# Router products placed inside a later output projection, the last tile's norm on VectorE, and head turns issued ahead of scores

## The chip, the core and the metric

One NeuronCore of a Trainium2 chip runs the whole program in one launch. The metric is the device time of that launch in microseconds; where several runs are given it is their median. The traces come from the hardware profiler. TensorE is PE in the rows (PEld is its weight load), VectorE is DVE, ScalarE is ACT, GpSimd is POOL, SyncE is SP.

## What is computed

The program is one layer of a diffusion backbone over 1024 latent tokens with 256 context tokens. The parts that matter here are grouped-query attention, the output projection with its LayerNorm, and the routing of the mixture of experts:

```python
q_l, k_l, v_l = gqa_heads(gq_l, gk_l, gv_l, q_norm_g, k_norm_g, rope_g)      # 8 heads, 2 key-value heads, 64 wide
yb_l = merge_heads(gqa_attend(q_l, concat([k_c, k_l]), concat([v_c, v_l])))  # softmax(q k^T) v
out_l = concat([ya_l, yb_l, yc_l], axis=-1) @ w_out                          # 1024 x 1024
x = layer_norm(alpha * x + g1 * out_l, ln1_g, ln1_b)
h = x * (1.0 + sc2) + sh2
probs = softmax(h @ router_w)                                                # 16 experts, then top-2 by group
```

Everything is float32; large products are split into a high and a low part and made of three products each.

## The kernel before

The program is a chain of blocks, each with one instruction list for each engine, joined by semaphores. In every list the order is written out by hand, and an engine works through its list in that order; a wait holds all that stands behind it on that engine. Two blocks are touched.

**The attention block** walks through 48 units `n`; a unit is 256 queries of one head. Units 0 to 31 (below `DU`) are the eight grouped-query heads, four units each; the rest are differential heads. A unit has five steps `j`. In each step TensorE transposes 256 columns of softmax weights (`turn_weights`, L1124) into one of two PSUM banks that serve in turn as slots (`bank(slot)`); ACT or DVE copies them out (L901, L1018), and a slot can be written again only when the slot two before it has been read (`slot_wait`). Between these steps stand the scores of the next unit (`score`, L1104 and L1105): in a grouped-query unit all of the first tile's at step 0, the large part of the second tile's at step 2 and the small part at step 3. When a tile's scores are complete, DVE takes the row maximum (`maximum`, L983), and ACT the exponentials (L877 for 256 keys, L885 for 1024, each followed by a row that reads its accumulated sum). The queries and keys of a coming head are prepared by *turns*: GpSimd repeats them (`repeat`, L801), TensorE transposes them into a slot (`turn`, L1085), ACT writes the high part (`turn_hi`, L862), DVE the low part (`turn_lo`, L977 for queries and L972 for keys), and only then the slot is free. `HOST_STEPS` says at which steps of the running head the turns of the next stand. During the grouped-query heads there are 27: 19 at step 2, 3 at step 0 (in units 24, 25 and 26) and 5 at step 4. In a step TensorE issues first the scores, then the turns, then the weights; DVE takes first the maximum, then the turn's low part; ACT has the turn's high part first in its step. At step 3 the output of the unit before is turned back (`turn_back`, L1145) ahead of the small score part.

**The output block** goes over eight tiles `t` of 128 tokens. On TensorE: `turn_y(t+1)` (six transposes, L1454), `project(t)` (two halves of 24 products each into PSUM banks 2 and 3, L1466), `turn_h(t-1)` (eight transposes of the modulated tile, L1474), `route(t-1)` (router products of 16 columns, L1481). `route` waits for ACT's copy of the transposed tile (`h_copy`, L1285). The next `project` waits until DVE has made both L1323 (projection times gate, out of PSUM) and L1326 (plus the residual), told by the semaphore `y_ev`. DVE goes on with the norm (L1330 to L1336) and the gain (L1340); GpSimd adds the bias (L1265) and multiplies by the modulation (L1270); DVE adds the shift (`shift_h`, L1310), after which `turn_h` may run. GpSimd also makes the low part of two of the eight slices that the projection reads (`ya_part`, L1254). After the eight tiles follows the routing, from L1351 on, and then the experts.

Of the kernel before, what the change touches and what calls it, by code (L numbers as in the profile page):

```python
# [14 lines left out]
ALU = mybir.AluOpType  # L15
# [56 lines left out]
def build(nc, A, out):  # L72
# [11 lines left out]
    with ExitStack() as whole:  # L84
# [611 lines left out]
        def ended_at(n, j):  # L696

            return [t for t, part in scores_at(n, j) if part]
# [237 lines left out]
        def _(dve):  # L936
# [28 lines left out]
            def turn_lo(r):  # L965
                x, slot = turns[r], slot_turn[r]
                cols = slice(x.t0 * P, (x.t0 + x.nt) * P)
                dve.wait_ge(a2["hi_d"], r + 1)
                if x.is_k:
                    rows = slice(64, 128) if x.kind is gqa else slice(32, 64)  # L970
                    hi_part = dst = KB[rows, x.slot, cols]
                    dve.tensor_tensor(dst, ps[rows, bank(slot), 0:x.nt * P], hi_part.bitcast(F32), ALU.subtract).then_inc(a2["dve_free"], 1)  # L972
                else:
                    rows = slice(0, 128) if x.kind is gqa else slice(64, 96)
                    hi_part = QB[rows, x.slot, cols]
                    dst = QB[rows, x.slot + 1, cols] if x.kind is gqa else hi_part
                    dve.scalar_tensor_tensor(out=dst, in0=ps[rows, bank(slot), 0:x.nt * P], scalar=x.kind.scale, in1=hi_part.bitcast(F32),  # L977
                                             op0=ALU.mult, op1=ALU.subtract).then_inc(a2["dve_free"], 1)
# [25 lines left out]
            def squares(n):  # L1004

                at = (n // 4 - GH) * ST + 2 * (n % 4)
                dve.wait_ge(a2["sq_d"], n - DU + 1)
                dve.tensor_reduce(rst[:, 0, at:at + 2], sq[:, n % 2, :, :], AX.X, ALU.add).then_inc(a2["ssq_d"], 1)
# [15 lines left out]
            for n in range(UNITS):  # L1024
                for j in range(NSTEP):
                    if j == 3 and n:
                        output(n - 1)
                    if j == 2 and n >= DU + 2:
                        squares(n - 2)
                    for t in ended_at(n, j):  # L1030
                        maximum(t)
                    if j in (1, 3) and n + 1 >= DU and n + 1 < UNITS:
                        ratio(n + 1, j // 2)
                    for r in turns_at(n, j):
                        turn_lo(r)
                    for r in row_parts_at(n, j):
                        row_parts(r)
                    for r in row_sums_at(n, j):
                        row(r)
                    step_by_dve(n, j)  # L1040
# [15 lines left out]
        def _(pe):  # L1056
# [95 lines left out]
            for n in range(UNITS):  # L1152
                for j in range(NSTEP):
                    if j == 3 and n:
                        turn_back(n - 1)
                    for t, part in scores_at(n, j):
                        score(t, part)
                    for r in turns_at(n, j):
                        turn(r)
                    for r in row_parts_at(n, j):  # L1160
                        row_part(r)
                    for r in row_sums_at(n, j):
                        row_sum(r)
                    turn_weights(n, j)
                    if j == 1 and n:
                        values(NSTEP * n - 2)
                        values(NSTEP * n - 1)
                    if j == 4:
                        for i in range(3):
                            values(NSTEP * n + i)  # L1170
# [40 lines left out]
        p3.close()  # L1211

        a3 = {n: sem(n) for n in (
            "c3_in", "pad_out", "xt0", "xt1", "yt_mm", "yt_hi", "yt_lo", "ya_lo", "y_mm", "y_ev", "ln_sq", "ln_rt", "x1g", "x1_done",
            "h_mul", "h_done", "x1_out0", "x1_out1", "h_out0", "h_out1", "ht_mm", "ht_cp", "lg_mm", "sm_in",
            "sm_ex", "mask_d", "cnt_mm", "z_in", "pos_d", "tokb_d", "gateb_d", "slot_mm")}
        block = blk.enter_context(nc.Block())
# [27 lines left out]
        @block.gpsimd  # L1245
        def _(pool):
            pool.memset(zeros[:, :], 0.0).then_inc(a3["z_in"], 1)

            def ya_part(t):

                pool.wait_ge(a3["yt_hi"], t + 1)
                if t >= 2:
                    pool.wait_ge(a3["y_mm"], t - 1)
                pool.tensor_tensor(yTl[:, t % 2, 0:LF, :], ya[:, :, t * P:(t + 1) * P], yTh[:, t % 2, 0:LF, :].bitcast(F32), ALU.subtract)\  # L1254
                    .then_inc(a3["ya_lo"], 1)

            ya_part(0)
            for t in range(ST):
                if t + 1 < ST:
                    ya_part(t + 1)  # L1260

                pool.wait_ge(a3["x1g"], t + 1)
                if t == 0:
                    pool.wait_ge(a3["c3_in"], 16 * 7)
                pool.tensor_tensor(x1[:, t % 2, :], x1[:, t % 2, :], ln1[:, 1, :], ALU.add).then_inc(a3["x1_done"], 1)  # L1265
                pool.wait_ge(a3["x1_done"], t + 1)
                if t >= 2:
                    pool.wait_ge(a3[f"h_out{t % 2}"], 16 * (t // 2))
                    pool.wait_ge(a3["ht_mm"], t - 1)
                pool.tensor_tensor(hh[:, t % 2, :], x1[:, t % 2, :], mrow[:, 2, :], ALU.mult).then_inc(a3["h_mul"], 1)  # L1270
# [29 lines left out]
        def _(dve):  # L1300
# [7 lines left out]
            def shift_h(t):  # L1308
                dve.wait_ge(a3["h_mul"], t + 1)
                dve.tensor_tensor(hh[:, t % 2, :], hh[:, t % 2, :], mrow[:, 1, :], ALU.add).then_inc(a3["h_done"], 1)  # L1310

            lo_part(0)
            for t in range(ST):
                if t + 1 < ST:
                    lo_part(t + 1)
                if t:
                    shift_h(t - 1)
                s_ = st3[:, t % 2, :]

                dve.wait_ge(a3["y_mm"], t + 1)  # L1320
                if t == 0:
                    dve.wait_ge(a3["c3_in"], 16 * 7)
                ch.link(dve.tensor_tensor(res[:, :].rearrange("p (a b) -> p a b", a=2), ps[:, 2:4, :],  # L1323
                                          mrow[:, 0, :].rearrange("p (a b) -> p a b", a=2), ALU.mult))
                dve.wait_ge(a3[f"xt{t % 2}"], 16 * (t // 2 + 1))
                dve.scalar_tensor_tensor(out=res[:, :], in0=xt[:, t % 2, :], scalar=ALPHA, in1=res[:, :], op0=ALU.mult, op1=ALU.add)\  # L1326
                    .then_inc(a3["y_ev"], 1)
                dve.wait_ge(a3["y_ev"], t + 1)
                for b in range(2):
                    ins = dve.bn_stats(s_[:, 6 * b:6 * b + 6], res[:, b * 512:(b + 1) * 512])  # L1330
                ch.link(ins)
                ch.link(dve.bn_aggr(s_[:, 12:14], s_[:, 0:12]))
                dve.tensor_scalar(s_[:, 13:14], s_[:, 13:14], EPS, None, ALU.add).then_inc(a3["ln_sq"], 1)
                dve.wait_ge(a3["ln_rt"], t + 1)
                ch.link(dve.reciprocal(s_[:, 15:16], s_[:, 14:15]))
                ch.link(dve.tensor_scalar(res[:, :], res[:, :], s_[:, 12:13], s_[:, 15:16], ALU.subtract, ALU.mult))  # L1336
                if t >= 2:
                    dve.wait_ge(a3[f"x1_out{t % 2}"], 16 * (t // 2))
                    dve.wait_ge(a3["h_mul"], t - 1)
                dve.tensor_tensor(x1[:, t % 2, :], res[:, :], ln1[:, 0, :], ALU.mult).then_inc(a3["x1g"], 1)  # L1340
                dve.wait_ge(a3["x1g"], t + 1)
            shift_h(ST - 1)


# [104 lines left out]
        def _(pe):  # L1449
# [7 lines left out]
            def project(t):  # L1457
                pe.wait_ge(a3["yt_lo"], t + 1)
                pe.wait_ge(a3["ya_lo"], t + 1)
                if t:  # L1460
                    pe.wait_ge(a3["y_ev"], t)
                for b in range(2):
                    cols = slice(b * 512, (b + 1) * 512)
                    for k in range(KD):
                        for j, (x, y) in enumerate(((yTh, woh), (yTl, woh), (yTh, wol))):
                            mm = pe.matmul(ps[:, 2 + b, :], x[:, t % 2, k, :], y[:, k, cols], start=(k == 0 and j == 0), stop=(k == KD - 1 and j == 2))  # L1466
                mm.then_inc(a3["y_mm"], 1)
# [17 lines left out]
            for t in range(ST):  # L1485
                if t + 1 < ST:
                    turn_y(t + 1)
                project(t)
                if t:
                    turn_h(t - 1)  # L1490
                    route(t - 1)
            turn_h(ST - 1)
            route(ST - 1)

# [480 lines left out]
```

## Time and profile before

| | us |
|---|---|
| median of 3 runs (1551.57 to 1554.47) | 1551.96 |
| the profiled execution | 1550.55 |
| its span, first to last instruction | 1548.7 |
| TensorE products busy over the span | 1276.4 |
| VectorE / ScalarE / GpSimd busy | 927.0 / 749.8 / 361.5 |
| mean granted TensorE clock, share of full | 0.919 |
| grouped-query heads, 310 to 622: length, TensorE busy | 312.00, 273.05 |
| one tile of the output block, 963.33 to 980.48: length, TensorE busy | 17.15, 16.04 |

In a timeline row stand the start in us from the span's start, the time from the first start to the last end of the merged instructions, engine, line, operation, output and inputs, partitions by elements, and the count; in brackets the idle time of the engine just before and what ended it. Matmuls are pipelined, so successive starts, not durations, tell how long a stream of them takes.

### The profile page before, as it was taken

The numbers are of one execution on the slowest core, as the hardware profiler recorded it, in microseconds if no ns is written. First come the engines' busy times: TensorE is split into PE (matmuls) and PEld (weight loads), VectorE is DVE, ScalarE is ACT, GpSimd is POOL, SyncE is SP. The second block draws the span as 40 slices with busy tenths as digits, with TensorE's granted clock in tenths as the row PEclk, the third lists the DMA queues.
The fourth block names the chain that finished last, engine by engine and source line by source line (L and its number), as shares of the span: only waits on it lengthen the run. The fifth ranks groups of instructions, "written<-read, shape, count | busy, mean of one in ns | idle before, by whom it ended". The sixth has DMA issues, their size and how long they took to land. (4 is left out here: it accounts for less than half of the span.)

```text
span 1548.7 us, 21334 instructions
## 1 busy us (share of the span) xinstructions
PE 1276.4 (82%) x6616; PEld 953.2 (62%) x6616; DVE 927.0 (60%) x1322; ACT 749.8 (48%) x1241; POOL 361.5 (23%) x338
## 2 busy tenths in 40 slices
PE   7798799979999978788786699943799999999930
PEld 1576476856666656544444477732688888888830
DVE  0827875245555545687786445546553458789827
ACT  0435562145666655678878301103432347678622
POOL 0320402013000000246456522311011112112104
PEclk9899799979999999799999799865899999999975
DMA  8410111060000000052310232214553779899924
GB/s 347 135 55 28 56 47 62 24 208 15 8 8 10 1 8 9 6 174 70 110 62 1 87 125 86 78 54 193 229 184 94 232 242 337 324 345 396 326 45 199
DMA packets 68694, 194.34 MB, mean 125 GB/s; under 512 B 26352, under 2 KB 29424, under 8 KB 56464
## 3 DMA queue, kind: packets, MB, share of 16 engines
q1 hardware_dynamic: 62112, 169.77, 29.2%
q0 software_dynamic: 6512, 23.66, 6.4%
q8 instruction: 41, 0.67, 0.2%
q14 instruction: 29, 0.24, 0.0%
HBM read 163.05 MB, written 30.36 MB: 125 GB/s over the span
## 5 line engine op out<-in xcount | busy, mean ns | idle before, releaser
L983 DVE TENSOR_REDUCE NB<-ps 128x1 f32<-128x1280 f32 x128 | 190.7, 1490 | 83.8 <-PE ps L1105 60.6
L1124 PE MATMUL ps<-ident,EX 128*128 128x128 f32 x960 | 143.0, 282 | 26.6 <-ACT wt L901 9.4
L1564 DVE TENSOR_TENSOR wlo<-wraw,whi 128x1024 fp32r<-128x1024 f32 x112 | 133.4, 1225 | 22.6 <-ACT whi L1664 16.7
L1798 PE MATMUL ps<-whi,xTh 128*128 128x512 f32 x352 | 140.5, 399 | 4.8 <-DVE xTl L1728 4.8
L1124 PEld LDWEIGHTS ps<-ident,EX 128*128 128x128 f32 x960 | 110.5, 145 | 54.1 <-issue 35.9
L1664 ACT ACTIVATE whi<-wraw 128x1024 fp32r<-128x1024 f32 x112 | 118.0, 1061 | 42.8 <-PE ps L1798 30.2
L1798 PE MATMUL ps<-whi,xTl 128*128 128x512 f32 x352 | 138.3, 393 | 0.0
L1798 PE MATMUL ps<-wlo,xTh 128*128 128x512 f32 x352 | 138.3, 393 | 0.0
L885 ACT ACTIVATE EX<-ps,NB 128x1024 f32<-128x1024 f32 x96 | 107.1, 1115 | 1.1
L481 PE MATMUL ps<-whi,xhi 128*128 128x512 f32 (+1 forms) x224 | 91.2, 407 | 12.2 <-POOL wlo L244 12.2
L244 POOL TENSOR_TENSOR wlo<-wraw,whi 128x512 fp32r<-128x512 f32 x32 | 49.7, 1579 | 209.6 <-ACT whi L256 209.6
L801 POOL COPY st<-raw 128x384 f32<-128x384 f32 (+3 forms) x59 | 29.1, 513 | 295.9 <-PE ps L1085 219.6
L877 ACT ACTIVATE EX<-ps,NB 128x256 f32<-128x256 f32 x96 | 45.4, 473 | 96.8 <-DVE NB L983 96.6
L901 ACT ACTIVATE wt<-ps 128x512 f32<-128x512 f32 x128 | 75.7, 591 | 31.7 <-PE ps L1124 31.0
L481 PE MATMUL ps<-whi,xlo 128*128 128x512 f32 (+1 forms) x224 | 87.5, 390 | 0.0
L1108 PE MATMUL ps<-KB,QB 96*128 96x512 f32 (+1 forms) x192 | 65.9, 419 | 26.2 <-ACT E1a L877 11.3
L481 PE MATMUL ps<-wlo,xhi 128*128 128x512 f32 (+1 forms) x224 | 87.4, 390 | 0.0
L1135 PE MATMUL ps<-wt,V 128*64 128x256 f32 x640 | 85.8, 399 | 0.0
L1104 PE MATMUL ps<-KB,QB 128*128 128x512 f32 (+1 forms) x192 | 79.5, 414 | 2.6 <-DVE KB L972 0.9
L1018 DVE COPY wt<-ps 128x512 f32<-128x512 f32 x112 | 76.4, 683 | 8.6 <-PE ps L1124 8.0
L820 POOL TENSOR_TENSOR EX<-EX,E1a 128x256 f32<-128x256 f32 (+1 forms) x32 | 48.7, 1543 | 134.6 <-ACT E1a L891 134.6
L1798 PEld LDWEIGHTS ps<-whi,xTh 128*128 128x128 f32 x352 | 66.9, 190 | 18.9 <-DVE xTl L1728 4.9
(280 smaller groups left out, 2869.6 us busy)
## 6 DMA issues: line engine op xcount, KB each, us to landing
wraw<-in_wexp SPq DMA_DIRECT2D x84, 1024.0 KB, 9.5
wraw<-in_w_in SPq DMA_DIRECT2D x32, 256.0 KB, 4.0
row_h<-in_ada_w SPq DMA_DIRECT2D x4, 2048.0 KB, 9.3
row_l<-in_ada_w SPq DMA_DIRECT2D x4, 2048.0 KB, 9.6
adar<-in_ada_w SPq DMA_DIRECT2D x2, 3072.0 KB, 18.2
xraw<-in_xT SPq DMA_DIRECT2D x4, 1280.0 KB, 21.1
row_l<-in_w_out SPq DMA_DIRECT2D x2, 2048.0 KB, 13.9
xt<-in_x SPq DMA_DIRECT2D x8, 512.0 KB, 3.5
```

What stands on the lines that cost most here:

```text
L481: mm = pe.matmul(dst, x, y, start=(k == 0 and j == 0), stop=(k == n_k - 1 and j == 2))
L885: act.activation(dst[:, keys], banks.rearrange("p a b -> p (a b)"), ACT.Exp, bias=NB[:, t % 4:t % 4 + 1], accum_out=SM[:, q % 8, m, 1:2]). ...
L901: act.activation(wt[:, u % 5, :], ps[:, bank(slot_step[u]), :], ACT.Copy).then_inc(a2["act_free"], 1)
L983: dve.tensor_reduce(NB[:, t % 4:t % 4 + 1], flat[:, T:2 * T] if t % 2 else flat[:, 0:T], AX.X, ALU.max, negate=True).then_inc(a2["mx_d"], 1)
L1018: dve.tensor_copy(wt[:, u % 5, :], ps[:, bank(slot_step[u]), :]).then_inc(a2["dve_free"], 1)
L1104: pe.matmul(ps[:, b, at], QB[:, sl, cols], KB[:, kv, keys], start=True, stop=False)
L1108: mm = pe.matmul(ps[:, b, at], QB[0:96, sl, cols], KB[0:96, sl ^ 2, keys], start=True, stop=True)
L1124: mm = pe.transpose(ps[:, bank(slot), b * 256 + a * P:b * 256 + (a + 1) * P], EX[:, (2 * n + a) % 4, kt * P:(kt + 1) * P], ident[:, :])
L1135: mm = pe.matmul(ps[64 * b:64 * b + 64, 7, 0:256], v[:, 2 * j + b, :], wt[:, u % 5, b * 256:(b + 1) * 256], start=(j == 0), stop=(j == NST ...
L1564: eng.tensor_tensor(wlo4[:, u, :], wraw4[:, u, :], whi4[:, u, :].bitcast(F32), ALU.subtract).then_inc(a4[name], 1)
L1664: act.activation(whi4[:, u, :], wraw4[:, u, :], ACT.Copy).then_inc(a4["up_hi"], 1)
L1798: mm = pe.matmul(dst, x, y[:, u, cols], start=first and j == 0, stop=last and j == 2)
```

## The change

Four edits in two blocks. In units below 32 the turns stand ahead of the scores on TensorE and the turn's low part ahead of the maximum on DVE; from unit 32 on the order stays. In the output block a new semaphore `y_rd` is raised when DVE has read the projection out of PSUM (L1323), and the next projection waits for that instead of `y_ev`. The router products of tile `t-2` are issued between the halves of `project(t)`; those of tiles 6 and 7 follow after the loop. For the last tile DVE makes the bias and the modulation product that GpSimd makes for the others.

```diff
@@ attention block, DVE
+                    for r in turns_at(n, j):
+                        if n < DU:
+                            turn_lo(r)
                     for t in ended_at(n, j):
                         maximum(t)
                     if j in (1, 3) and n + 1 >= DU and n + 1 < UNITS:
                         ratio(n + 1, j // 2)
                     for r in turns_at(n, j):
-                        turn_lo(r)
+                        if n >= DU:
+                            turn_lo(r)
@@ attention block, TensorE
+                    for r in turns_at(n, j):
+                        if n < DU:
+                            turn(r)
                     for t, part in scores_at(n, j):
                         score(t, part)
                     for r in turns_at(n, j):
-                        turn(r)
+                        if n >= DU:
+                            turn(r)
@@ output block, GpSimd
-            for t in range(ST):
-                if t + 1 < ST:
-                    ya_part(t + 1)
+            for t in range(ST - 1):
+                ya_part(t + 1)
@@ output block, DVE
-                ch.link(dve.tensor_tensor(res[:, :].rearrange("p (a b) -> p a b", a=2), ps[:, 2:4, :],
-                                          mrow[:, 0, :].rearrange("p (a b) -> p a b", a=2), ALU.mult))
+                dve.tensor_tensor(res[:, :].rearrange("p (a b) -> p a b", a=2), ps[:, 2:4, :],
+                                  mrow[:, 0, :].rearrange("p (a b) -> p a b", a=2), ALU.mult).then_inc(a3["y_rd"], 1)
+                dve.wait_ge(a3["y_rd"], t + 1)
...
+            last = (ST - 1) % 2
+            dve.tensor_tensor(x1[:, last, :], x1[:, last, :], ln1[:, 1, :], ALU.add).then_inc(a3["x1_done"], 1)
+            dve.wait_ge(a3["x1_done"], ST)
+            dve.wait_ge(a3[f"h_out{last}"], 16 * (ST // 2 - 1))
+            dve.wait_ge(a3["ht_mm"], ST - 2)
+            dve.tensor_tensor(hh[:, last, :], x1[:, last, :], mrow[:, 2, :], ALU.mult).then_inc(a3["h_mul"], 1)
             shift_h(ST - 1)
@@ output block, TensorE, project(t)
                 if t:
-                    pe.wait_ge(a3["y_ev"], t)
+                    pe.wait_ge(a3["y_rd"], t)
                 for b in range(2):
                     cols = slice(b * 512, (b + 1) * 512)
+                    if b == 1 and t >= 2:
+                        route(t - 2)
@@ output block, TensorE, the loop over tiles
                 project(t)
                 if t:
                     turn_h(t - 1)
-                    route(t - 1)
+            route(ST - 2)
             turn_h(ST - 1)
             route(ST - 1)
```

## Rows read from the trace of the kernel before

**Rows 1.** Windows view, two stretches: length, busy (count) by engine, clock, DMA.

```profile
core 0: us, PE busy (x) PEld busy (x) DVE busy (x) ACT busy (x) POOL busy (x), PEclk, DMA share, GB/s
310.00:622.00 312.00, 273.05 (x1838) 200.15 (x1839) 166.66 (x253) 182.56 (x407) 30.88 (x40) 0.97 0.11 33
963.33:980.48 17.15, 16.04 (x80) 13.41 (x79) 9.00 (x11) 2.34 (x4) 5.48 (x3) 0.90 0.27 94
```

**Rows 2.** Timeline, 963 to 968: between two projections; start, us, engine, line.

```profile
963.33 1.03 PE L1474 MATMUL ps<-ident,hh 128*128 128x128 f32 x8
963.53 1.22 DVE L1323 TENSOR_TENSOR res<-ps,mrow 128x1024 f32<-128x1024 f32 x1 [3.70 <-PE ps L1466]
964.40 1.02 ACT L1285 ACTIVATE hT<-ps 128x1024 f32<-128x1024 f32 x1 [12.30 <-PE ps L1474]
...
965.48 1.96 PE L1481 MATMUL ps<-rw,hT 128*128 128x16 f32 x16 [1.11 <-ACT hT L1285]
...
967.28 0.85 PE L1454 MATMUL ps<-ident,ysm 128*128 128x128 f32 x6
...
967.89 0.65 PE L1466 MATMUL ps<-woh,yTh 128*128 128x512 f32 x1
```

**Rows 3.** Timeline, 898 to 912: from the first projection's end past the second.

```profile
897.98 0.82 PE L1454 MATMUL ps<-ident,ysm 128*128 128x128 f32 x6
...
900.81 0.47 PE L1466 MATMUL ps<-woh,yTh 128*128 128x512 f32 x1 [2.02 <-DVE res L1326]
...
909.93 1.74 DVE L1310 TENSOR_TENSOR hh<-hh,mrow 128x1024 f32<-128x1024 f32 x1 [3.99 <-POOL hh L1270]
...
911.78 1.04 PE L1474 MATMUL ps<-ident,hh 128*128 128x128 f32 x8
```

**Rows 4.** Windows view: granted clock (after the busy times) in three short stretches.

```profile
899.90:903.30 3.40, 2.49 (x11) 2.12 (x12) 2.99 (x7) 0.85 (x3) 0.00 (x0) 1.00 0.41 133
968.00:971.40 3.40, 3.40 (x11) 2.63 (x10) 3.16 (x4) 1.12 (x2) 1.01 (x1) 0.51 0.27 105
548.40:552.40 4.00, 2.60 (x22) 1.71 (x20) 2.78 (x3) 1.65 (x4) 0.35 (x1) 1.00 0.01 2
```

**Rows 5.** Timeline, 407 to 410: a turn at step 2 of a grouped-query unit.

```profile
407.58 0.60 PE L1085 MATMUL ps<-ident,st 128*128 128x128 f32 x4
...
408.00 0.20 ACT L885 ACTIVATION_READ_ACCUMULATOR EX<-ps,NB 128x1 f32 x1
...
408.21 0.60 ACT L862 ACTIVATE QB<-ps 128x512 fp32r<-128x512 f32 x1
...
408.84 0.69 DVE L977 SCALAR_TENSOR_TENSOR QB<-ps,QB 128x512 fp32r<-128x512 f32 x1 [2.01 <-ACT QB L862]
...
409.68 0.63 PE L1145 MATMUL ps<-J,OT 128*128 128x64 f32 x4 [1.07 <-DVE QB L977]
```

**Rows 6.** Timeline, 1019 to 1028: the last tile's way to its shift.

```profile
1019.98 1.23 DVE L1340 TENSOR_TENSOR x<-res,ln 128x1024 f32<-128x1024 f32 x1
1021.29 2.34 POOL L1265 TENSOR_TENSOR x<-x,ln 128x1024 f32<-128x1024 f32 x1 [11.70 <-DVE x L1340]
...
1026.14 1.23 DVE L1310 TENSOR_TENSOR hh<-hh,mrow 128x1024 f32<-128x1024 f32 x1 [4.94 <-POOL hh L1270]
```

**Rows 7.** Timeline, 560 to 565: a turn at step 0 (unit 25; unit 26 repeats it).

```profile
560.75 0.50 PE L1104 MATMUL ps<-KB,QB 128*128 128x512 f32 x1
...
562.02 0.60 PE L1085 MATMUL ps<-ident,st 128*96 128x128 f32 x4
562.22 1.49 DVE L983 TENSOR_REDUCE NB<-ps 128x1 f32<-128x1280 f32 x1 [2.42 <-PE ps L1105]
...
563.74 0.68 DVE L972 TENSOR_TENSOR KB<-ps,KB 32x512 fp32r<-32x512 f32 x1
...
564.57 0.63 PE L1124 MATMUL ps<-ident,EX 128*128 128x128 f32 x4 [1.52 <-DVE KB L972]
```

**Rows 8.** Timeline, 548 to 551: the same step in unit 24.

```profile
548.11 0.21 ACT L885 ACTIVATION_READ_ACCUMULATOR EX<-ps,NB 128x1 f32 x1
...
550.85 0.63 PE L1124 MATMUL ps<-ident,EX 128*128 128x128 f32 x4 [1.40 <-DVE QB L977]
```

More of the change, by code:

```diff
@@ L1213, in build @@
         a3 = {n: sem(n) for n in (
-            "c3_in", "pad_out", "xt0", "xt1", "yt_mm", "yt_hi", "yt_lo", "ya_lo", "y_mm", "y_ev", "ln_sq", "ln_rt", "x1g", "x1_done",
+            "c3_in", "pad_out", "xt0", "xt1", "y_rd", "yt_mm", "yt_hi", "yt_lo", "ya_lo", "y_mm", "y_ev", "ln_sq", "ln_rt", "x1g", "x1_done",
             "h_mul", "h_done", "x1_out0", "x1_out1", "h_out0", "h_out1", "ht_mm", "ht_cp", "lg_mm", "sm_in",
```

## The prediction

> **What bounds the kernel now.** I read the page first for the stages, then the windows view for each stage that the change touches, then the timeline of one unit and one tile of it. The windows say that both stages belong to TensorE: it is busy for 273 of 312 us in the grouped-query heads and for 16.04 of 17.15 us in one tile of the output block, where VectorE works 9.00 and GpSimd 5.48 [rows 1]. So a shorter TensorE sequence shortens the stage, as long as nobody whom it waits for becomes late. In the output block the reader is to look at what stands between two projections: L1474 at 963.33, an idle wait of 1.11 us for ScalarE's copy, the router products from 965.48, L1454 from 967.28, and the next projection only at 967.89, which is 4.56 us without a product of 512 columns [rows 2]. The second thing is the clock: after that stretch the granted clock is 0.51 for 3.4 us, the low level of 1.2 GHz, while after the gap that follows the first projection, 2.02 us idle but without router products, it is 1.00, the level of 2.4 GHz [rows 3, 4]. The tile's mean of 0.90 [rows 1] is made by that.
>
> **The output block, per tile.** Call T the end of a projection, which is the start of the next L1474 when nothing is waited for.
> - The gap. Behind project(t) stand now only eight transposes L1474 and six L1454. Six take 967.89 - 967.28 = 0.61 us [rows 2], so fourteen take about 1.42. The next projection also waits for y_rd: L1323 ends at 963.53 + 1.22 = 964.75 [rows 2], and TensorE goes on 0.15 us after a VectorE release (409.53 to 409.68, [rows 5]). That is T + 1.57, the later of the two, so the gap is 1.57 us. With the old wait for y_ev it would be another 1.2 us, one VectorE pass of that size.
> - The projection. At the high level it takes 911.78 - 900.81 = 10.97 us [rows 3]. In the usual tile it takes from 967.89 to 980.48, 12.59 us [rows 1, 2], 1.62 more, which is the price of the low stretch.
> - The router products move inside the projection and take TensorE time still: 967.28 - 965.48 = 1.80 us [rows 2]. Their wait of 1.11 us is covered, because ScalarE's copy is done about 2.1 us after the projection before (965.42 against 963.33, [rows 2]) and the middle of the next projection comes some 7 us after it. If that cover is gone, it costs the same 1.11 again.
> - Sum at the high level: 1.57 + 10.97 + 1.80 = 14.34 us against 17.15, a gain of 2.81 a tile. That the clock stays high has to be argued: the longest stretch without products of 512 columns is then 1.57 us between projections or 1.80 us inside one, where now it is 4.56. A stretch of 2.83 us (897.98 to 900.81), partly idle, left the clock at 1.00 [rows 3, 4].
> - What is late next. turn_h(t) needs the shift L1310 of tile t. Measured at the first tile, it can start 911.78 - 897.98 = 13.80 us after T [rows 3], and TensorE would come to it after 14.34. It just fits, with 0.5 us to spare. VectorE's list has L1323 of the next tile behind the same L1310, at T + 13.7, also in time. For the second projection it does not fit: it starts 1.2 us earlier and ends near 910.5, but L1474 waits until 911.78 as before, so nothing is won there.
>
> By tiles: the second projection gives 0. The third starts 1.42 us after 911.78 instead of 4.56 and gives 4.56 + 12.59 - 1.42 - 10.97 - 1.80 = 2.96. Four more give 4 x 2.81 = 11.24. The last has no L1454, 16.54 us now, and gives 2.20. Together 16.4 us.
>
> **The last tile's norm.** Now L1340 ends at 1021.21, and the shift ends at 1027.37 after two GpSimd passes of some 2.34 us each and their hand-overs [rows 6]. On VectorE three passes of 1.23 us (the size of L1340 and L1310) with three hand-overs of about 0.04 make 3.8 us, so the shift ends near 1025.0: a gain of 2.35 us, all of it on the path, because L1474, ScalarE's copy, the router products and the routing follow one after the other. GpSimd's list simply ends one tile earlier. SyncE's store of the last tile waits for the same semaphores and goes earlier. The two new waits, for the store of tile 5 and for turn_h(5), concern work a tile and a half back; VectorE has nothing else queued there. Output block: 16.4 + 2.35 = 18.75 us.
>
> **The turns ahead of the scores.**
> - Five of the 27 turns stand at step 4, which has no scores there: no change.
> - Nineteen stand at step 2. TensorE idles for 1.07 us ahead of L1145 because the turn's slot is free only after L862 and L977 [rows 5]. With the change the transposes run some 0.9 us earlier. But ScalarE's list has the exponential of 1024 keys ahead of L862: it reads its sum until 408.20 and L862 starts at 408.21, while the transposes end at 408.18 [rows 5]. ScalarE therefore starts L862 at the same moment, and the large score part, moved back by four transposes (0.41 us), is needed only with the small part behind L1145. I take 0. The ends are a gain of 19 x 1.07 = 20 us, if ScalarE were free, and a loss of 19 x 0.41 = 8 us, if the moved scores were waited for. The row nearest to the question is L862's start, and it says 0.
> - Three stand at step 0, and there the order of VectorE changes too. Now the maximum holds VectorE from 562.22 to 563.71, the low part follows at 563.74 to 564.42, and TensorE stands for 1.52 us until 564.57 [rows 7]. With the change the transposes start at 560.75 and end 0.60 later, L862 (0.59) and L972 (0.68) follow and end near 562.7, and the scores are complete then too, 0.41 later than now. TensorE goes on without the stall, while the maximum comes about 0.45 later. That reaches the next exponential and eats a little of the gain: I take 1.4 of 1.52. Unit 26 repeats this. In unit 24 ScalarE is in its exponential until 548.32 [rows 8], so L862 and the low part end near 549.65 and TensorE stands 0.5 us still, with the maximum 1.0 later: 0.9 of 1.40. Together 3.7 us; the ends are 0 (the later maximum eats all) and 1.52 + 1.52 + 1.40 = 4.4.
>
> GpSimd repeats four turns ahead, and a turn that runs earlier only frees its staging earlier. No DMA is moved past another.
>
> **Sum.** 18.75 + 3.7 = 22.4 us. Of the profiled execution's 1550.55 that leaves 1528.1. This execution lies 1.4 us below the median of the runs, so I forecast 1551.96 - 22.4 = 1529.5 us. What lies behind the output block (routing, experts, last norm) starts when its inputs are there and is only shifted.
>
> **Rivals.**
> 1. *The clock falls all the same.* If the transposes and router products count for little, each projection keeps its low stretch of 1.62 us: six times, 9.7 us, so 1539.2. For it: the low stretch follows the router products in the row [rows 2, 4]. Against it: in the heads the clock is 1.00 in a stretch of 4 us in which a good half of TensorE's 22 products are transposes [rows 4]. The Trainium skill, "TensorE: Matmul & The Clock Gate", section Part 4 on PE-mode transpose, says that transposes do not count as busy for the clock the way products do; by it this rival is likelier, and the heads' row speaks against it as far as it goes. I give it 11 in 100.
> 2. *The shift L1310 becomes the bound.* Then TensorE waits ahead of L1474, and a tile takes the chain's time instead of 14.34. The margin is 0.5 us; L1310 takes 1.74 beside GpSimd's work and 1.23 without it [rows 3, 6], so hand-over and overlap of that size decide. Another microsecond on the chain costs 0.5 x 6 = 3 us: 1532.5. Chance 9 in 100.
> 3. *ScalarE is earlier at step 2 than the row says.* Then up to 20 us more: 1509.5. ScalarE's order is fixed in its list, so 3 in 100.
> 4. *Slower than before.* The router products in mid-projection drop TensorE to its low level and the rest of the stream stays there. A projection at the low level throughout costs about another 10.97 us; the forecast gain is used up from two such projections on, and six would give 1595. Against it: even now the clock is back after 3.4 us of products [rows 4]. Chance 2 in 100.
> 5. *The change does not do what it says*: y_rd frees TensorE no earlier than y_ev because something else is later, L1454 or the low parts of the next tile. With y_ev's time a tile takes 1.2 more, 7 us in all: 1536.6. Chance 3 in 100.
>
> **Chances and range.** The forecast holds 72 in 100, between 1525.5 and 1533.5 (the unknown ends of the turns and the runs' own spread). The range takes in rivals 1, 2 and 5: 1525.5 to 1540. About 0.2%, some 3 us, is what a measurement of this kernel can tell from no change. Faster 0.97, within 0.2% 0.01, slower 0.02.
>
> **What would show it.** Right: projections about 14.3 us apart with a clock near 1.00 throughout; no idle time ahead of L1481 in tiles 0 to 5; L1466's wait named after L1323 and not L1326; L983's group unchanged in count; the 1.07 us ahead of L1145 still there, and the stalls of L1124 on L972 at step 0 gone. Wrong: a clock of 0.5 behind the moved L1481; idle time ahead of L1474 on L1310 in every tile; L1145's idle time shrunk, which would show that ScalarE was not the holder.

## The result and the profile after

| | us |
|---|---|
| before, median of 4 runs (1551.57 to 1554.47) | 1552.16 |
| after, median of 4 runs (1524.07 to 1527.96) | 1525.92 |
| ratio, 95% interval | 0.9825, 0.9805 to 0.9844 |
| profiled execution after, its span | 1526.27, 1524.4 |
| mean granted TensorE clock | 0.927 (before 0.919) |

The medians differ by 26.2 us where the forecast's sum was 22.4. The median lies just above the range's low end of 1525.5; by the ratio, 0.9825 x 1551.96 = 1524.8, it lies 0.7 below it. So the direction and the large terms came out, and something is missing in the sum. To find it I compare positions in the two profiled executions: the start of a step after against the start of the same step before.

| stretch | forecast | measured gain |
|---|---|---|
| units 24 to 26, turns at step 0 (with unit 24's turn at step 2, about 0.15) | 0.9 + 1.4 + 1.4 | 1.30 + 1.51 + 1.52 = 4.33 |
| the other turns at step 2 | 0 | mostly 0.09 to 0.19 each, 1.9 in all |
| other clock phases in the attention block | none | +1.0 in the first unit, -2.5 in the differential heads |
| output block, first L1454 to the routing (154.32 to 134.85) | 18.75 | 19.47 |
| from the routing to the end (514.59 to 514.56) | 0 | 0.03 |

They add up to 24.2 us; the two executions differ by 24.3. The remaining 1.9 us of the medians' 26.2 is not placed: the two profiled executions are simply not at the medians of their kernels. In the code of after, L1104/1105 are L1108/1109, L1085 is L1089, L1124 is L1128, L1145 is L1149; in the output block L1454 is L1468, L1466 is L1482, L1474 is L1490, L1481 is L1497, L1323 is L1330, L1326 is L1334, L1310 is L1317, L1265 and L1270 are L1272 and L1277, L1285 (`h_copy`) is L1292, L1351 (start of the routing) is L1365.

**The output block.** Timeline, its first L1454 and the start of the routing, in before (two rows) and after.

```profile
879.82 1.51 PE L1454 MATMUL ps<-ident,ysm 128*128 128x128 f32 x6 [5.12 <-PEq L1174]
1034.14 0.29 DVE L1351 TENSOR_REDUCE rsm<-ps 128x8 f32<-128x128 f32 x1 [6.77 <-PE ps L1481]
...
875.04 1.51 PE L1468 MATMUL ps<-ident,ysm 128*128 128x128 f32 x6 [5.12 <-PEq L1182]
1009.89 0.29 DVE L1365 TENSOR_REDUCE rsm<-ps 128x8 f32<-128x128 f32 x1 [6.77 <-PE ps L1497]
```

Windows view of after: one tile, all projections from the first on, and the 3.4 us behind a gap between two projections.

```profile
949.14:963.53 14.39, 14.39 (x79) 12.31 (x78) 9.00 (x11) 2.23 (x4) 5.44 (x3) 1.00 0.31 112
882.60:998.60 116.00, 110.43 (x583) 93.23 (x581) 67.03 (x85) 14.83 (x27) 37.51 (x20) 1.00 0.31 118
950.71:954.11 3.40, 3.40 (x17) 2.84 (x16) 2.99 (x7) 1.03 (x3) 0.00 (x0) 1.00 0.35 94
```

Timeline of after, 949 to 951, TensorE and VectorE between two projections.

```profile
949.14 1.03 PE L1490 MATMUL ps<-ident,hh 128*128 128x128 f32 x8
949.34 1.23 DVE L1330 TENSOR_TENSOR res<-ps,mrow 128x1024 f32<-128x1024 f32 x1 [0.94 <-PE ps L1482]
950.01 0.82 PE L1468 MATMUL ps<-ident,ysm 128*128 128x128 f32 x6
950.71 0.47 PE L1482 MATMUL ps<-woh,yTh 128*128 128x512 f32 x1
```

The gap is 950.71 - 949.14 = 1.57 us, the forecast's figure, where it was 4.56 [rows 2]. The clock behind it is 1.00 instead of 0.51 [rows 4], and it stays there for all 116 us. A tile takes 14.39 us (forecast 14.34, before 17.15 [rows 1]), and the view counts TensorE as busy in all of it.

Lines view of after, three groups of TensorE: busy, mean ns, idle time just before and what ended it.

```profile
L1482 PE MATMUL ps<-woh,yTh 128*128 128x512 f32 x128 | 51.7, 404 | 1.3 <-DVE res L1330 1.3
L1497 PE MATMUL ps<-rw,hT 128*128 128x16 f32 x128 | 16.7, 273 | 2.2 <-ACT hT L1292 2.2
L1149 PE MATMUL ps<-J,OT 128*128 128x64 f32 x192 | 29.3, 276 | 26.5 <-DVE QB L977 13.6 <-DVE rpart L963 8.7 <-DVE KB L972 3.4
```

The projection waits for L1330 and no longer for the residual sum; the router products wait only in the last two tiles (1.11 each), in place of 8.9 us in the same view of before. The third row says what did not go: 26.5 us of idle time ahead of the turn back, 27.5 before.

Timeline of after, the first tile (two rows) and the last.

```profile
904.13 1.75 DVE L1317 TENSOR_TENSOR hh<-hh,mrow 128x1024 f32<-128x1024 f32 x1 [4.00 <-POOL hh L1277]
905.93 1.09 PE L1490 MATMUL ps<-ident,hh 128*128 128x128 f32 x8 [1.04 <-DVE hh L1317]
...
999.37 1.23 DVE L1351 TENSOR_TENSOR x<-x,ln 128x1024 f32<-128x1024 f32 x1
1000.63 1.23 DVE L1355 TENSOR_TENSOR hh<-x,mrow 128x1024 f32<-128x1024 f32 x1
1001.89 1.23 DVE L1317 TENSOR_TENSOR hh<-hh,mrow 128x1024 f32<-128x1024 f32 x1
1003.17 1.97 PE L1490 MATMUL ps<-ident,hh 128*128 128x128 f32 x8 [6.71 <-DVE hh L1317]
```

In the first tile TensorE waits for the shift, 1.04 us, as foretold. In the last, three VectorE passes take 1003.12 - 999.37 = 3.75 us where two GpSimd passes and one on VectorE took 6.16 [rows 6].

**The turns.** Timeline of after, 405 to 409, the same unit as [rows 5].

```profile
405.14 0.66 PE L1089 MATMUL ps<-ident,st 128*128 128x128 f32 x4
...
405.61 1.12 ACT L885 ACTIVATE EX<-ps,NB 128x1024 f32<-128x1024 f32 x1
...
406.61 0.21 ACT L885 ACTIVATION_READ_ACCUMULATOR EX<-ps,NB 128x1 f32 x1
406.70 0.60 ACT L862 ACTIVATE QB<-ps 128x512 fp32r<-128x512 f32 x1
...
407.33 0.69 DVE L977 SCALAR_TENSOR_TENSOR QB<-ps,QB 128x512 fp32r<-128x512 f32 x1 [1.89 <-ACT QB L862]
...
408.17 0.63 PE L1149 MATMUL ps<-J,OT 128*128 128x64 f32 x4 [1.01 <-DVE QB L977]
```

The transposes now end at 405.80, 0.9 us ahead of L862, so ScalarE holds the turn. But L862 starts at 406.70, before the row that reads the accumulator ends at 406.82. Before, it started 0.21 after that row's start [rows 5], now 0.09: about 0.1 us that TensorE's late transposes had cost, in most of the 19 turns (those of units 2, 25 and 26 gain nothing).

Timeline of after, 556 to 560, the turn at step 0 of unit 25, as [rows 7].

```profile
556.94 0.64 PE L1089 MATMUL ps<-ident,st 128*96 128x128 f32 x4
...
557.62 0.59 ACT L862 ACTIVATE KB<-ps 96x512 fp32r<-96x512 f32 x1 [0.32 <-PE ps L1089]
...
558.25 0.68 DVE L972 TENSOR_TENSOR KB<-ps,KB 32x512 fp32r<-32x512 f32 x1 [2.26 <-ACT KB L862]
...
558.59 1.12 PE L1128 MATMUL ps<-ident,EX 128*128 128x128 f32 x8
558.96 1.49 DVE L983 TENSOR_REDUCE NB<-ps 128x1 f32<-128x1280 f32 x1
```

The stall of 1.52 us ahead of the weights is gone, and nothing is idle behind the later maximum.

### The profile page after: what moved, and what is told of

The parts are those of the page before. It is cut to its first block and busy times, and to the rows that moved or that the text cites. A ratio compares the mean times of both kernels' runs of the same rounds, so it can differ in the third digit from the quotient of the medians.

```text
span 1524.4 us, 21333 instructions
## 1 busy us (share of the span) xinstructions
PE 1263.7 (83%) x6616; PEld 945.0 (62%) x6616; DVE 929.7 (61%) x1324; ACT 747.4 (49%) x1241; POOL 354.5 (23%) x336
## 5 line engine op out<-in xcount | busy, mean ns | idle before, releaser
L1128 PE MATMUL ps<-ident,EX 128*128 128x128 f32 x960 | 142.3, 282 | 25.3 <-ACT wt L901 9.2
L1128 PEld LDWEIGHTS ps<-ident,EX 128*128 128x128 f32 x960 | 110.4, 144 | 54.9 <-issue 31.0
L1108 PE MATMUL ps<-KB,QB 128*128 128x512 f32 (+1 forms) x192 | 78.6, 410 | 2.8 <-ACT EX L877 1.0
```

The source lines that it names most:

```text
L1108: pe.matmul(ps[:, b, at], QB[:, sl, cols], KB[:, kv, keys], start=True, stop=False)
L1128: mm = pe.transpose(ps[:, bank(slot), b * 256 + a * P:b * 256 + (a + 1) * P], EX[:, (2 * n + a) % 4, kt * P:(kt + 1) * P], ident[:, :])
```

## The experiments

Before was timed beside each group of four kernels (26, 13 and 19 runs). Its medians were 1551.6, 1553.52 and 1552.59, with single runs from 1544.26 to 1560.68. A single execution therefore says little about 2 or 3 us, and I read each term from positions inside the profile, and the total from the ratio.

**The parts one by one.** The first kernel (out_only) is the changed one with the turns put back behind the scores, and on VectorE their low part back behind the maximum; of TensorE's list:

```diff
                     for r in turns_at(n, j):
-                        if n < DU:
-                            turn(r)
...
-                        if n >= DU:
-                            turn(r)
+                        turn(r)
```

The second (turns_only) has the turns ahead of the scores and the output block of before. The third and fourth (turns_step2, turns_step0) are the second with the turns of one step alone, here step 2, again on both engines:

```diff
                     for r in turns_at(n, j):
-                        if n < DU:
+                        if n < DU and j == 2:
                             turn(r)
```

> The output block's edits alone (read wait, router products between the halves, last tile's norm); turns and scores in the order of before. If the parts add up: about 19 us under the kernel before, 1533, with the span from the first L1454 to L1351 about 135 us against 154.3 before, projections 14.4 us apart and a granted clock near 1.00 in each. Rival, the earlier start of the block made the gain: then the block would be longer here by several us. In the heads nothing should move.

> The turns ahead of the scores in units below 32 alone; the output block as before. If the turns' gain reaches the end: 4.8 to 7.2 us under the kernel before, 1545 to 1547. Rival, the differential heads give it back, as the last two us of the changed kernel suggest: 1549 to 1552, with the clock at its low level in more stretches of the differential heads than before.

> Only the 19 turns at step 2 stand ahead of the scores, those at steps 0 and 4 as before. My prediction said 0 us here, because ScalarE was read as the holder of L862. The theory now, that TensorE held L862 by about 0.1 us: each such turn gains 0.10 to 0.18 us, 2.5 us in all by unit 31, and the idle time ahead of the output turn falls only from 1.07 to about 1.01 a time. Units 24 to 26 should show no gain of their own at step 0.

> Only the three turns at step 0 (units 24 to 26) stand ahead of scores and maximum. My prediction said 0.9, 1.4 and 1.4 us, 3.7 together; the changed kernel's positions say 1.30, 1.51 and 1.52, 4.3 together. If the gain comes from the order on VectorE and the slot alone, it is 4.3 here too and units 0 to 23 do not move; if it needed the step-2 turns, it is less.

| kernel | median, runs | ratio, interval | from positions |
|---|---|---|---|
| out_only | 1529.56, 4 | 0.9855, 0.983 to 0.9881 | block 154.32 to 134.88; 19.44 |
| turns_only | 1545.78, 9 | 0.9961, 0.9943 to 0.9979 | 0.28 a head at step 2; 1.30, 1.51, 1.51 at step 0 |
| turns_step2 | 1549.61, 10 | 0.9978, 0.9959 to 0.9996 | 2.10 by unit 29; in units 24 to 26 only the 0.15 of unit 24's turn at step 2 |
| turns_step0 | 1547.9, 10 | 0.9972, 0.9956 to 0.9989 | flat to unit 22, then 1.17, 1.51, 1.51 |

The parts add up: 0.0145 + 0.0039 = 0.0184 against 0.0175 for the whole, inside the intervals. The turns at step 2 are worth 2 us, not 0, and not 20. Those at step 0 are worth 1.17 + 1.51 + 1.51 = 4.19 us alone; the rest of unit 24's 1.30 is its turn at step 2.

**What holds the turns at step 2.** I had said ScalarE, by one row. This edit takes ScalarE out and leaves the order as changed; `hi_on_dve` marks the 19 turns, and ScalarE skips them.

```diff
+                if hi_on_dve[r]:
+                    dve.wait_ge(a2["pt_full"], slot + 1)
+                    dve.tensor_scalar(top, ps[0:x.kind.rows, bank(slot), 0:x.nt * P], 1.0 if x.is_k else x.kind.scale, None, ALU.mult)\
+                        .then_inc(a2["hv_d"], 1)
+                    dve.wait_ge(a2["hv_d"], sum(hi_on_dve[:r + 1]))
```

> The changed kernel, and in addition the 19 turns at step 2 of the grouped-query heads have their high part written by VectorE instead of ScalarE, directly ahead of its low part. Theory (ScalarE's exponential is what holds the turn: with the changed order the transposes end at 441.49, but ScalarE starts the high part only at 442.39): VectorE is idle there and can start at about 441.55; two passes of 0.68 and 0.69 end at 442.95, TensorE goes on at about 443.1 instead of 443.86, so each turn's wait ahead of the turn back shrinks from 1.01 to about 0.25 us and 19 turns give 0.76 x 19 = 14 us more than the changed kernel, down to 10 if later steps give some back: about 1513, 1510 to 1517. Rival (the turn back waits for something else, the output copy or the slot of the weights): the wait stays near 1.0, and the time stays at 1526.

1510.09 us (1503.60 to 1511.95), ratio 0.9705, 0.9678 to 0.9731. Timeline of this kernel, the unit of 442 in after.

```profile
437.42 0.66 PE L1099 MATMUL ps<-ident,st 128*128 128x128 f32 x4
...
437.87 1.12 ACT L887 ACTIVATE EX<-ps,NB 128x1024 f32<-128x1024 f32 x1
438.12 0.69 DVE L974 TENSOR_SCALAR QB<-ps 128x512 fp32r<-128x512 f32 x1 [0.41 <-PE ps L1099]
...
438.84 0.69 DVE L987 SCALAR_TENSOR_TENSOR QB<-ps,QB 128x512 fp32r<-128x512 f32 x1
...
439.68 0.63 PE L1159 MATMUL ps<-J,OT 128*128 128x64 f32 x4 [0.21 <-DVE QB L987]
```

VectorE writes the high part while ScalarE is still in its exponential. The wait ahead of the turn back is 0.21 instead of 1.01; over the whole run its group has 13.0 us of idle time instead of 26.5. The two turns of a head now give 1.76 us against before, where the order alone gave 0.28. The other half, the same edit on the kernel before:

> The kernel before, the 19 turns at step 2 still behind the scores on TensorE, but with their high part written by VectorE instead of ScalarE. Theory (each of the two, TensorE's order and ScalarE, holds the turn by itself, and neither change alone pays): the transposes end at 408.18, VectorE needs until about 409.64 for both parts where it now ends at 409.53, so L1145 starts at the same time within 0.1 us and 19 turns change the time by 0 to 2 us: 1550 to 1554. Rival (ScalarE alone is the holder and the order is of no matter): 0.8 us a turn, about 1537.

1551.86 us (10 runs), ratio 0.999, 0.9979 to 1.0. Timeline, 406 to 409, the unit of [rows 5].

```profile
406.46 0.60 PE L1095 MATMUL ps<-ident,st 128*128 128x128 f32 x4
...
407.10 0.69 DVE L974 TENSOR_SCALAR QB<-ps 128x512 fp32r<-128x512 f32 x1 [1.36 <-PE ps L1095]
...
408.66 0.63 PE L1155 MATMUL ps<-J,OT 128*128 128x64 f32 x4 [1.17 <-DVE QB L987]
```

Now VectorE waits for the transposes, and each turn is 0.1 us later than before (the positions lose 1.5 us over units 2 to 29). So per turn: order alone +0.14, engine alone -0.1, both +0.88. Two holders ended within 0.1 us of each other; taking away one shows the other.

**What the earlier release is worth.** The changed kernel with the old wait:

```diff
-                    pe.wait_ge(a3["y_rd"], t)
+                    pe.wait_ge(a3["y_ev"], t)
```

> The changed kernel, but project(t) waits as before for the residual sum L1326 of the tile before, and not for the reading of PSUM. Theory (the earlier release is worth one VectorE pass): from the second projection on each gap between projections is 1.2 to 1.3 us longer, the projections come 15.6 us apart instead of 14.40, and the output block loses about 7 us of its 19.5: 1533. Rival (the block goes at the pace of the shift or of the clock, and the release does not matter): projections stay 14.4 apart, 1526.

1533.99 us (4 runs), ratio 0.9883, 0.986 to 0.9905. Windows view, one tile and the stretch after the first gap; then the timeline's rows of two projections' starts, the second projection's and a later one's.

```profile
948.87:964.55 15.68, 14.54 (x80) 12.30 (x78) 8.99 (x11) 2.23 (x4) 5.46 (x3) 1.00 0.29 103
...
890.60:893.90 3.30, 3.30 (x9) 2.55 (x9) 2.90 (x5) 1.21 (x3) 0.50 (x1) 0.50 0.32 132
```

```profile
889.18 0.47 PE L1482 MATMUL ps<-woh,yTh 128*128 128x512 f32 x1 [2.01 <-DVE res L1334]
...
951.70 0.47 PE L1482 MATMUL ps<-woh,yTh 128*128 128x512 f32 x1 [1.14 <-DVE res L1334]
```

The tile takes 15.68 us, 1.29 more, the wait for the residual sum back in its place. The block loses 9.5 us, not 7: after its first gap the clock is at 0.50, which the expectation had not counted (the low stretch costs 1.62 a projection by [rows 1, 2, 3]). And the release alone, on the kernel before (the same line the other way, with `y_rd` raised at L1323):

> The kernel before with one edit: project(t) waits for the reading of PSUM, not for the residual sum. Theory (with the router products between two projections, the wait of 1.11 us for ScalarE's copy and the products themselves end later than the residual sum, so its release binds nobody): the tile stays at 17.15 us, the second projection starts 1.2 us earlier and hands that back at the wait for the shift; output block unchanged within 0.3 us, time 1551 to 1553. Rival (the release alone is worth a VectorE pass per tile): 7 us, about 1545.

1552.33 us (10 runs), ratio 1.0003, 0.9981 to 1.0026. Windows view, one tile and the 3.4 us behind its gap.

```profile
963.04:980.21 17.17, 16.06 (x80) 13.39 (x79) 9.01 (x11) 2.34 (x4) 5.49 (x3) 0.90 0.25 94
967.70:971.10 3.40, 3.40 (x11) 2.67 (x10) 3.16 (x4) 1.13 (x3) 1.00 (x1) 0.56 0.26 102
```

Nothing: the copy and the router products stand in the way for longer than the residual sum. The release pays only once the products are gone from there.

**Where the router products stand, and the clock.** They go right behind project(t), where their copy is long done:

```diff
-                    if b == 1 and t >= 2:
-                        route(t - 2)
...
                 project(t)
+                if t >= 2:
+                    route(t - 2)
                 if t:
                     turn_h(t - 1)
```

> The changed kernel, but the router products of tile t-2 stand right behind project(t), ahead of turn_h(t-1), and not between the halves of project(t). Between the products of two projections then lie some 1.8 + 1.4 = 3.2 us without 512 columns, with TensorE nearly always busy, where the changed kernel has 1.57 and the kernel before 4.56. Theory (what mattered in the old order was the stretch without large products, of 4.56 us with waits in it): at 3.2 us I cannot say from the rows which side it falls, since the first gap before (2.83) left the clock at 1.00. If the clock holds, projections come 1.80 + 1.42 + 10.97 = 14.2 us apart, the wait for VectorE's reading is hidden behind the router products, and the time is 1525. If the clock falls, each projection from the third on takes 1.62 more, 15.8 apart, and the time is 1534 to 1536.

1521.72 us (1521.33 to 1526.07), ratio 0.9793, 0.9777 to 0.9809. Windows view, one tile and the start of a projection; timeline between two projections.

```profile
951.36:965.55 14.19, 14.19 (x80) 12.28 (x80) 9.00 (x12) 2.23 (x4) 5.48 (x3) 1.00 0.31 113
938.65:942.05 3.40, 3.40 (x18) 2.81 (x17) 2.99 (x7) 1.86 (x4) 0.00 (x0) 1.00 0.43 154
```

```profile
935.47 1.85 PE L1495 MATMUL ps<-rw,hT 128*128 128x16 f32 x16
...
937.17 1.07 PE L1488 MATMUL ps<-ident,hh 128*128 128x128 f32 x8
938.08 0.82 PE L1468 MATMUL ps<-ident,ysm 128*128 128x128 f32 x6
...
938.65 0.48 PE L1480 MATMUL ps<-woh,yTh 128*128 128x512 f32 x1
```

Between two projections lie 938.65 - 935.47 = 3.18 us of router products and transposes, and the clock is 1.00. So it was not the place between the halves that kept the clock up; in the kernel before, the same products and transposes with the wait for ScalarE among them (4.56 us) are followed by 0.51 [rows 4]. That is not always so: in turns_only, whose output block is that of before, the same gap of 4.56 us ahead of the third projection was followed by 1.00 (911.21 to 914.61). The tile is 0.2 us shorter than in after, since TensorE does not wait for VectorE's reading, and the block 3.5 us shorter (131.37): 1.85 of that because the last projection no longer has router products in it, ahead of the last tile's norm.

The same order with the old wait (`y_ev`):

> Router products of tile t-2 right behind project(t), and project(t+1) waiting for the residual sum L1326 as in the kernel before. Theory (the earlier release is worth something only where nothing else stands between two projections): products 1.8 and transposes 1.42 take 3.2 us, the residual sum is ready 2.8 us after the projection, so projections stay 14.2 apart and the time is that of the same order with the new wait, 1521.7 within 1.5. Rival (the release is worth 1.2 us a tile in any order): 15.4 apart, 1529.

1526.69 us (4 runs), ratio 0.9838, 0.979 to 0.9887. Windows view, a tile, and a stretch of the second projection.

```profile
895.00:898.10 3.10, 3.10 (x8) 2.42 (x8) 2.69 (x6) 1.21 (x3) 0.28 (x1) 0.50 0.37 135
950.11:964.30 14.19, 14.19 (x80) 12.28 (x80) 9.00 (x12) 2.23 (x4) 5.50 (x3) 1.00 0.31 113
```

The tiles are 14.19 us, as the theory says, but the total misses it by 5 us in the medians and by 3.1 in the block. That lies in the first two projections (15.05 and 15.41 us apart, 13.93 and 13.70 with the new wait): there are no router products yet to hide the release, and the clock falls to 0.50 there.

**The last tile's norm alone**, on the kernel before, with GpSimd's list ending one tile earlier as in the changed kernel:

```diff
+            dve.tensor_tensor(x1[:, last, :], x1[:, last, :], ln1[:, 1, :], ALU.add).then_inc(a3["x1_done"], 1)
...
+            dve.tensor_tensor(hh[:, last, :], x1[:, last, :], mrow[:, 2, :], ALU.mult).then_inc(a3["h_mul"], 1)
```

> The kernel before with one edit: VectorE makes the last tile's bias and modulation. Theory (all of it on the path): from the last tile's L1340 to its shift's end 3.8 instead of 6.2 us, the routing starts 2.35 us earlier counted from the first L1454, and the time is about 1549. Rival (the router softmax or the SyncE store behind it is the holder): less than 0.5 us.

1546.39 us (10 runs), ratio 0.9973, 0.9949 to 0.9997; the total is blurred, the block 151.87 instead of 154.32: 2.45 us, of which 2.39 lie between the L1474 of the last tile but one and the routing.

**A faster kernel.** It is the changed kernel with VectorE writing the high part of the step 2 turns, the router products behind the projection, and the first tile's norm on VectorE too; of the last:

```diff
+                if t == 0:
+                    dve.tensor_tensor(x1[:, 0, :], x1[:, 0, :], ln1[:, 1, :], ALU.add).then_inc(a3["x1_done"], 1)
+                    dve.wait_ge(a3["x1_done"], 1)
+                    dve.tensor_tensor(hh[:, 0, :], x1[:, 0, :], mrow[:, 2, :], ALU.mult).then_inc(a3["h_mul"], 1)
```

> The changed kernel with three more edits: the high part of the step 2 turns on VectorE, the router products of tile t-2 behind project(t), and the first tile's bias and modulation on VectorE as well. Theory: the first gives 15 to 16 us and the second 3.5 us, as measured alone; the third takes away the wait of 1.04 us ahead of the first turn_h (VectorE needs 2.5 us for what GpSimd made in 4.9). They lie in different places and add up: 1525.9 - 15.8 - 3.5 - 1.0 = 1505.6, 1502 to 1509. Rival (they share a cover, so the parts don't add): over 1509.

1505.5 us (1504.06 to 1508.18), ratio 0.9706, 0.9657 to 0.9755; 20.4 us under after in the medians, 18.5 by the two ratios. The ratios do not tell it from hi_dve (0.9705); that the two later edits add something is read from the block alone, which is 130.07 us against 135.01 in hi_dve, and 1.3 shorter than with the products behind the projection alone. Timeline of its first tile.

```profile
881.00 1.65 DVE L1360 TENSOR_TENSOR x<-x,ln 128x1024 f32<-128x1024 f32 x1
882.68 1.23 DVE L1362 TENSOR_TENSOR hh<-x,mrow 128x1024 f32<-128x1024 f32 x1
...
884.69 1.22 DVE L1326 TENSOR_TENSOR hh<-hh,mrow 128x1024 f32<-128x1024 f32 x1
...
886.56 1.03 PE L1501 MATMUL ps<-ident,hh 128*128 128x128 f32 x8
```

The transposes L1501 have no wait in front: the shift ended at 885.91.

## Why the prediction was right and where it was wrong

- **The gap and the tile: right.** 1.57 us forecast and measured; 14.34 against 14.39 for the tile. The reason, a release by VectorE's reading, pays only together with the moved products: read_wait_only is 1.0003, route_old_wait gives 1.29 us a tile back.
- **The clock: right in its result, but not by all of its reasons.** It stayed at 1.00 between the projections, and rivals 1 and 4 did not happen. One reason was that the first gap, 2.83 us with 2.02 idle, left it at 1.00 [rows 3, 4]; in route_old_wait the same gap, 2.83 us with 2.01 idle, is followed by 0.50, so that row was no assurance. The other reason holds: in route_after not only transposes but also the router products stand in the gap, and the clock stays up. The Trainium skill, "TensorE: Matmul & The Clock Gate", Part 4, has it that transposes do not count for the clock as products do; by it rival 1 was the likelier one, and here 14 transposes a gap, with 16 router products beside them in route_after, left the granted clock at 1.00. The gaps are 1.57 and 3.18 us, so this says nothing of longer stretches of transposes.
- **The shift: right, and close.** It just fits: no wait from the second tile on, 1.04 us at the first. Rival 2 did not happen.
- **The second projection "gives 0": right; the first was in no term.** From the first projection's end to the next L1474 pass 13.77 us in after and 13.80 before. But the first projection ended 17.13 us behind the block's first L1454 instead of 18.16, 1.03 earlier: a stretch of low clock that begins ahead of the block ended 7.5 us into it (at 882.6) instead of 9.7 (at 889.5). That is a clock phase, and it is more than the 0.7 us by which the block was undersized; the other terms together came 0.3 under the forecast.
- **The last tile: right**, 2.35 forecast, 2.38 in after, 2.39 alone.
- **The turns at step 0: undersized**, 3.7 against 4.19. In unit 24 ScalarE's exponential does hold L862 (the transposes end at 545.30, L862 starts at 545.69), but TensorE waits for it only 0.27 us ahead of the weights and not 0.5, and in units 25 and 26 the later maximum ate nothing.
- **The turns at step 2, "I take 0": wrong.** This is the step that failed. Half of the mechanism was right (with the turns ahead, ScalarE's list holds them; hi_dve gives 0.74 us a turn more), but for the order of before I read L862's start as the end of the accumulator row before it, 408.20 against 408.21. It was the transposes' end at 408.18, and ScalarE does not wait for that row to end. Most of these turns give 0.09 to 0.19, 2.1 us in all. So rival 3 came true with 2 of its 20 us. I had that end in the text and put none of it into the range.
- **Phases of the clock: missing in the sum.** In this pair they are +1.0 and -2.5 us in the attention block; out_only, whose attention block is that of before, reaches the output block 2.1 us earlier. Runs of one kernel lie 16 us apart at most. A range whose low end lay 4 us below the forecast was too narrow for that alone.
- **What the misses add up to.** Step 2 (2.1), step 0 (0.5) and the block (0.7) are 3.3 of the 3.8 us by which the medians exceed the sum. That the two nearly agree is in part luck: in this pair the other clock phases took 1.5 us away, and the profiled pair gained 1.9 less than the medians.

## What to carry to other kernels

When a row starts within 0.1 us of two possible releasers, the row does not say which one holds; taking away the later shows the other, and here the pair was worth 0.88 us a turn, where each alone gave 0.14 and -0.1. So look for an idle engine that can take over the second holder (VectorE had been idle for 1.9 us) before the order is called worthless. An earlier release pays where nothing else stands behind it: list what lies between two large streams of products, with its waits, and move the whole list or none.

## What was not expected of the hardware

- ScalarE's accumulator row does not hold the next activation to its end: L862 starts at 406.70, while that row is there from 406.61 to 406.82. A sum that lets L862 start at the row's end is 0.1 us too late here.
- The same gap is not always followed by the same clock. Behind the first projection, 2.83 us with 2.0 us of idle time were followed by 1.00 in the kernel before [rows 3, 4] and by 0.50 in route_old_wait; in that kernel's later tiles 2.83 us with 1.14 idle were followed by 1.00. Over all kernels here, the 2.83 us with 2.0 idle behind the first projection were followed by a low stretch in five (route_old_wait, route_after_old_wait, turns_only, turns_step2, turns_step0) and by 1.00 in three (before, last_tile_only, hi_dve_old_order). Neither the length of the gap nor its idle time alone decides; what tells these apart is open.
- A VectorE pass over 128x1024 takes 1.65 to 1.75 us beside a GpSimd pass and 1.22 to 1.23 without one (881.00 and 904.13 against 884.69 above; GpSimd's passes L1272 and L1262 run from 879.74 to 881.56 and from 904.06 to 904.80). The Trainium skill, "SBUF — State Buffer", section "Who interferes with whom", says that a VectorE instruction with two SBUF inputs contends with a GpSimd instruction that reads SBUF; these rows agree.
